# Stick-breaking attention: heads in pairs, laid between half groups of the query and key projection

## What was changed

- Queries and keys are projected alternately (query unit, key unit), each unit in two halves of 128 columns. Five halves run before the first scores; the other eleven are issued between the pairs of heads.
- Heads go in pairs. The score matmuls of a pair, one on partitions 0 to 63 and one on 64 to 127, are issued next to each other, as are the two value matmuls, which write the lower and the upper 64 partitions of one bank. Tails still run head by head, now for the pair before.
- The scratch of the softplus and of the weights has four buffers in place of three.
- The output product is in another order: the first half of the contraction for one column block is issued before the last heads are through, and the rows of the first twelve heads are kept in other tiles (`sb_out`).
- VectorE and ScalarE split the remaining units between pairs instead of ahead of the heads.

```diff
-        sb_a = work[:, 6144:6144 + 3 * QB].rearrange("p (b n) -> p b n", b=3)
+        sb_a = work[:, 6144:6144 + 4 * QB].rearrange("p (b n) -> p b n", b=4)
+        sb_e = work[:, 7680:7680 + 4 * QB].rearrange("p (b n) -> p b n", b=4)
...
+        def sb_out(j, r=slice(0, S)):
+            if j < 6:
+                return hTh[:, j // 2, j % 2, r], hTl[:, j // 2, j % 2, r]
+            return xTh[:, j, r], xTl[:, j, r]
+        def sb_rows(n):
+            return wk[:, n, :] if n < 2 else acc[:, n % 2, BANK:D]
...
                 if name == "sb":
                     w_in, w_out = a["sb_w_in"][0], a["sb_w_out"][0]
                     quarters(U, w_in, 2 * D)
-                    columns(U + 4, w_in, 0, 8)
-                    quarters(U + 12, w_out)
+                    qk = col_units(w_in[:, 0:2 * D])
+                    for j in range(4):
+                        load(U + 4 + 2 * j, qk[j], 8, GW)
+                        load(U + 5 + 2 * j, qk[4 + j], 8, GW)
+                    w_out = quarter_units(w_out)
+                    for j, (h, c) in enumerate(((0, 1), (0, 0), (1, 0), (1, 1))):
+                        load(U + 12 + j, w_out[h, c], 4, BANK)
...
             def sb_stage(U, turn_second):
                 row_product(U, lambda t, c: acc[:, t, c * BANK:(c + 1) * BANK], turn_second=turn_second)
-                for j in range(8):
-                    if j >= 4:
-                        pe.wait_ge(sbs["q_kept"], j - 3)
-                    group_up(U + 4 + j, j % 4)
-                pe.wait_ge(sbs["k_kept"], 4)
-                pe.wait_ge(sbs["v_kept"], 1)
-                pe.wait_ge(masks_ready, 2)
-                def scores(h):
-                    r = slice(HD * (h % 2), HD * (h % 2) + HD)
-                    z, q, k = wk[:, h % 4, :], sb_q[r, h // 2, :], sb_k[r, h // 2, :]
-                    nc.tensor.matmul(z[:, 0:S], k[:, 0:P], q, start=True, stop=False, skip_group_check=True)
-                    nc.tensor.matmul(z[:, S:QB], k[:, P:S], q[:, P:S], start=False, stop=False,
-                                     skip_group_check=True).then_inc(sbs["z_ready"], 1)
+                def group(n, half):
+                    if half == 0:
+                        wait_unit(U + 4 + n)
+                        if n >= 4:
+                            pe.wait_ge(sbs["k_kept" if n % 2 else "q_kept"], n // 2)
+                    wh, wl = slot(whi, U + 4 + n, 8), slot(wlo, U + 4 + n, 8)
+                    c = slice(half * P, (half + 1) * P)
+                    for k in range(KD):
+                        mm = product(sb_rows(n)[:, half * S:(half + 1) * S], (wh[:, k, c], wl[:, k, c]),
+                                     (xTh[:, k, :], xTl[:, k, :]), k == 0, k == KD - 1)
+                    if half:
+                        mm.then_inc(unit_done, 1)
+                def out_tile(u, c, k0, t):
+                    wait_unit(u)
+                    wh, wl = slot(whi, u, 4), slot(wlo, u, 4)
+                    for k in range(4):
+                        mm = product(acc[:, t, c * BANK:(c + 1) * BANK], sb_out(k0 + k, slice(t * P, (t + 1) * P)),
+                                     (wh[:, k, :], wl[:, k, :]), k0 + k == 0, k0 + k == KD - 1)
+                    return mm
+                def scores(p):
+                    pe.wait_ge(sbs["q_kept"], p // 2 + 1)
+                    pe.wait_ge(sbs["k_kept"], p // 2 + 1)
+                    if p >= 2:
+                        pe.wait_ge(sbs["raw_ready"], 2 * p - 2)
+                    heads = [(wk[:, (2 * p + e) % 4, :], sb_q[HD * e:HD * e + HD, p, :], sb_k[HD * e:HD * e + HD, p, :])
+                             for e in range(2)]
+                    for z, q, k in heads:
+                        nc.tensor.matmul(z[:, 0:S], k[:, 0:P], q, start=True, stop=False, skip_group_check=True)
+                    for z, q, k in heads:
+                        nc.tensor.matmul(z[:, S:QB], k[:, P:S], q[:, P:S], start=False, stop=False,
+                                         skip_group_check=True).then_inc(sbs["z_ready"], 1)
                 def tails(h):
                     pe.wait_ge(sbs["softplus_ready"], h + 1)
-                    z, sp = wk[:, h % 4, :], hid[:, h % 3, :]
+                    z, sp = wk[:, h % 4, :], sb_e[:, h % 4, :]
                     nc.tensor.matmul(z[:, 0:S], neg_tri[:, :], sp[:, 0:S], start=False, stop=False, skip_group_check=True)
                     nc.tensor.matmul(z[:, P:S], neg_ones[:, :], sp[:, S:QB], start=False, stop=False, skip_group_check=True)
                     nc.tensor.matmul(z[:, S:QB], neg_tri[:, :], sp[:, S:QB], start=False, stop=True,
                                      skip_group_check=True).then_inc(sbs["logits_ready"], 1)
-                def values(h):
-                    j, b = h // 2, HD * (h % 2)
-                    pe.wait_ge(sbs["weights_ready"], h + 1)
-                    if j >= 2 and h % 2 == 0:
-                        pe.wait_ge(sbs["out_kept"], j - 1)
-                    o, w = acc[b:b + HD, j % 2, :], sb_a[:, h % 3, :]
-                    nc.tensor.matmul(o[:, 0:S], sb_v[:, 0, h * HD:(h + 1) * HD], w[:, 0:S], start=True, stop=False,
-                                     skip_group_check=True)
-                    nc.tensor.matmul(o[:, P:S], sb_v[:, 1, h * HD:(h + 1) * HD], w[:, S:QB], start=False, stop=True,
-                                     skip_group_check=True).then_inc(sbs["out_ready"], 1)
-                for step in range(HEADS + 5):
-                    if step < HEADS:
-                        if step >= 4:
-                            pe.wait_ge(sbs["raw_ready"], step - 3)
-                        scores(step)
-                    if 0 <= step - 3 < HEADS:
-                        tails(step - 3)
-                    if step >= 5:
-                        values(step - 5)
-                pe.wait_ge(sbs["out_kept"], PAIRS)
-                row_product(U + 12, lambda t, c: acc[:, t, c * BANK:(c + 1) * BANK], last=True)
+                def values(p):
+                    pe.wait_ge(sbs["weights_ready"], 2 * p + 2)
+                    if p >= 2:
+                        pe.wait_ge(sbs["out_kept"], p - 1)
+                    heads = [(acc[HD * e:HD * e + HD, p % 2, :], sb_a[:, (2 * p + e) % 4, :], (2 * p + e) * HD) for e in range(2)]
+                    for o, w, at in heads:
+                        nc.tensor.matmul(o[:, 0:S], sb_v[:, 0, at:at + HD], w[:, 0:S], start=True, stop=False,
+                                         skip_group_check=True)
+                    for o, w, at in heads:
+                        nc.tensor.matmul(o[:, P:S], sb_v[:, 1, at:at + HD], w[:, S:QB], start=False, stop=True,
+                                         skip_group_check=True).then_inc(sbs["out_ready"], 1)
+                halves = iter([(n, half) for n in range(8) for half in range(2)])
+                def groups(count):
+                    for _ in range(count):
+                        group(*next(halves))
+                groups(4)
+                pe.wait_ge(sbs["v_kept"], 1)
+                groups(1)
+                pe.wait_ge(masks_ready, 2)
+                behind = {0: 2, 1: 2, 2: 1, 3: 2, 4: 3}
+                for p in range(PAIRS):
+                    scores(p)
+                    if p == 5:
+                        groups(1)
+                    if p >= 1:
+                        tails(2 * p - 2)
+                        tails(2 * p - 1)
+                    if p >= 2:
+                        values(p - 2)
+                    groups(behind.get(p, 0))
+                    if p == 6:
+                        pe.wait_ge(sbs["out_kept"], PAIRS // 2)
+                        out_tile(U + 12, 1, 0, 0)
+                out_tile(U + 12, 1, 0, 1).then_inc(unit_done, 1)
+                tails(HEADS - 2)
+                tails(HEADS - 1)
+                values(PAIRS - 2)
+                values(PAIRS - 1)
+                for t in range(T):
+                    pe.wait_ge(sbs["out_kept"], PAIRS - 1 + t)
+                    mm = out_tile(U + 13, 0, 0, t)
+                mm.then_inc(unit_done, 1)
+                for t in range(T):
+                    for c in range(2):
+                        mm = out_tile(U + 14 + c, c, 4, t)
+                        if t == T - 1:
+                            mm.then_inc(unit_done, 1)
+                    if t == 0:
+                        mm.then_inc(result, 1)
             def attention(name, sm, qT, kT, v, between):
...
                 A(hTh[:, 1].rearrange("p k s -> p (k s)"), wk[:, 3, :], ACT.Copy).then_inc(ple_s["high"], 1)
             def sb_stage(U):
-                for j in range(12):
-                    if j >= 8:
-                        act.wait_ge(unit_done, U + j + 1)
-                        A(sb_k[:, 2 * (j - 8):2 * (j - 7), :].rearrange("p j s -> p (j s)"), wk[:, j - 8, :],
-                          ACT.Copy).then_inc(sbs["k_kept"], 1)
-                    split_to(min(U + RING + j + 1, U + 16))
+                def keep_k(j):
```

(91 more changed lines are left out.)

## The computation

```python
def stick_breaking_attention(h, w_in, w_out):      # S=256, D=1024, 16 heads of 64
    qkv = (h @ w_in).reshape(b, s, 3, SB_HEADS, SB_HEAD_DIM)
    q, k, v = qkv[:, :, 0], qkv[:, :, 1], qkv[:, :, 2]
    ...
        z = jnp.einsum('bqhd,bkhd->bhqk', qb, k).astype(jnp.float32) * scale
        mask = k_idx[None, :] < q_idx[:, None]
        sp = jnp.where(mask, jax.nn.softplus(z), 0.0)
        tail = lax.cumsum(sp, axis=sp.ndim - 1, reverse=True) - sp
        log_a = jax.nn.log_sigmoid(z) - tail
        a = jnp.where(mask, jnp.exp(log_a), 0.0).astype(v.dtype)
        return jnp.einsum('bhqk,bkhd->bqhd', a, v)
    ...
    return merge_blocks(o) @ w_out
```

## The kernel as it stood

| | us |
|---|---|
| time, median of 3 | 1708.21 (1708.05 to 1710.14) |
| time of the profiled execution | 1704.36 |
| its span | 1702.6 |
| TensorE matmuls busy in the span | 1644.1 (97%) |
| VectorE busy | 957.6 (56%) |
| ScalarE busy | 773.1 (45%) |
| TensorE's mean granted clock over the span | 0.986 of full speed |

### Profiler output for the unedited kernel

How to read it: one execution, slowest core, us unless ns; L and a number is a source line. 1 busy time by engine, 2 the same in 40 slices (tenths; PEclk the granted TensorE clock), 3 DMA queues, 4 the chain that set the end, 5 groups by cost and what they waited for, 6 DMA issues and landing times.

```text
span 1702.6 us, 24305 instructions
## 1 busy us (share of the span) xinstructions
PE 1644.1 (97%) x10586; PEld 1487.0 (87%) x10586; DVE 957.6 (56%) x1052; ACT 773.1 (45%) x944; POOL 44.9 (3%) x119
## 2 busy tenths in 40 slices
PE   7999998999999999999999999998999999999998
PEld 7899897689999999987899998987999877889986
DVE  5545555445445555468655444576555667765556
ACT  5443444444434543456644344434444445544442
POOL 1000000100000000001000000000000001000000
PEclk9999998899999999999999999999999999999999
DMA  7555555026555465533356554446656442366552
GB/s 236 198 198 174 173 165 195 1 97 213 186 187 187 149 217 178 195 95 109 125 189 208 184 187 144 129 149 190 214 181 201 165 162 101 113 222 198 185 192 74
DMA packets 187864, 283.57 MB, mean 167 GB/s; under 512 B 5687, under 2 KB 142510, under 8 KB 187630
## 3 DMA queue, kind: packets, MB, share of 16 engines
q1 hardware_dynamic: 184702, 271.29, 48.3%
q0 software_dynamic: 3056, 10.73, 2.0%
HBM read 280.46 MB, written 1.05 MB: 165 GB/s over the span
## 4 chain that ended last, share of the span: by engine, by line
PE 85%; DVE 8%; ACT 3%; DMA 2%; issue 1%; SPq 0%; POOL 0%; DVEq 0%; ACTq 0%
PE wk L564 13%; PE wk L565 13%; PE wk L566 13%; PE acc L564 13%; PE acc L565 13%; PE acc L566 13%; DVE weights_low L1526 3%; ACT weights_high L1176 1%; DMA weights_raw<-mlp_w_up_dram 1%; PE wk L802 1%; DMA weights_raw<-ffn_w_in_dram 1%; PE wk L794 1%; DVE x_rows L1980 0%; PE wk L589 0%; PE acc L814 0%
## 5 line engine op out<-in xcount | busy, mean ns | idle before, releaser
L1526 DVE TENSOR_TENSOR weights_low<-weights_raw,weights_high 128x2048 fp32r<-128x2048 f32 (+1 forms) x258 | 586.1, 2275 | 515.8 <-ACT weights_high L1176 515.7
L1176 ACT ACTIVATE weights_high<-weights_raw 128x2048 fp32r<-128x2048 f32 (+1 forms) x258 | 489.3, 1899 | 244.0 <-PE acc L566 78.8
L564 PE MATMUL wk<-turned_high,weights_high 128*128 128x256 f32 x1936 | 549.3, 284 | 0.6 <-DVE weights_low L1526 0.6
L565 PE MATMUL wk<-turned_low,weights_high 128*128 128x256 f32 x1936 | 548.7, 283 | 0.0
L566 PE MATMUL wk<-turned_high,weights_low 128*128 128x256 f32 x1936 | 548.7, 283 | 0.0
L564 PEld LDWEIGHTS wk<-turned_high,weights_high 128*128 128x128 f32 x1936 | 372.3, 192 | 3.8 <-issue 1.3
L565 PEld LDWEIGHTS wk<-turned_low,weights_high 128*128 128x128 f32 x1936 | 372.3, 192 | 2.5
L566 PEld LDWEIGHTS wk<-turned_high,weights_low 128*128 128x128 f32 x1936 | 372.3, 192 | 0.0
L564 PE MATMUL acc<-weights_high,hidden_high 128*128 128x512 f32 x616 | 241.8, 393 | 7.2 <-DVE hidden_low L1648 7.2
L565 PE MATMUL acc<-weights_low,hidden_high 128*128 128x512 f32 x616 | 241.1, 391 | 0.0
L566 PE MATMUL acc<-weights_high,hidden_low 128*128 128x512 f32 x616 | 240.3, 390 | 0.0
(11 more groups left out here) (290 smaller groups left out, 1116.6 us busy)
## 6 DMA issues: line engine op xcount, KB each, us to landing
weights_raw<-ffn_w_in_dram SPq DMA_DIRECT2D x88, 1024.0 KB, 5.1
weights_raw<-ffn_w_out_dram SPq DMA_DIRECT2D x44, 1024.0 KB, 4.8
weights_raw<-mlp_w_up_dram SPq DMA_DIRECT2D x32, 1024.0 KB, 5.5
weights_raw<-mlp_w_down_dram SPq DMA_DIRECT2D x32, 1024.0 KB, 4.9
weights_raw<-sb_w_in_dram SPq DMA_DIRECT2D x12, 1024.0 KB, 5.1
weights_raw<-a_w_in_dram SPq DMA_DIRECT2D x12, 1024.0 KB, 5.2
weights_raw<-ple_w_gate_dram SPq DMA_DIRECT2D x8, 1024.0 KB, 5.0
weights_raw<-sb_w_out_dram SPq DMA_DIRECT2D x4, 1024.0 KB, 5.1
```

What stands on the lines that cost most here:

```text
L564: nc.tensor.matmul(dst, lh, rh, start=first, stop=False)
L565: nc.tensor.matmul(dst, lh, rl, start=False, stop=False)
L1176: A(part(whi, u), part(raw, u), ACT.Copy).then_inc(high_ready, 1)
L1526: V.tensor_tensor(part(wlo, u), part(raw, u), part(whi, u).bitcast(F32), ALU.subtract).then_inc(unit_ready, 1)
```

## On the chip

The edit saved 1.2% of the run time.

The changed kernel takes 1687.58 us (median; 1686.99 to 1688.71) against 1708.83 us, 21.2 us less; the ratio is 0.9876, 95% interval 0.9859 to 0.9893. In a second comparison it took 1686.26 against 1704.45, 18.2 us less, ratio 0.9891 (0.9872 to 0.9910). Both lie inside the forecast range of 1685 to 1702, on the fast side of 1693. The kernel before was measured again in each comparison (medians of 1708.83, 1705.41 and 1704.45 us), so a time is to be held against the one given beside it.

What follows compares the result with a forecast made beforehand. TensorE was taken to bound the stage, held back by the heads' waits and lowered clock. The terms 14.3 + 4 - 3 gave 15 us off, 1693 us, range 1685 to 1702.

Steps and rivals of the forecast that it cites:

- Idle stretches and a lowered clock cost 14.3 us: Heads stage, last projection to first output matmul: filled waits and full clock let 16 heads take 43.4 us, not 57.7.
- 3.4 us of waiting for the last softplus: End of the heads stage: TensorE was said to wait 3.4 us, from 331.50 to 334.88.
- The overlap is worth 4 us: Paired scores and values on different array halves: a quarter off both, 6 us, at a chance of two thirds: 4 us.
- New waits cost 3 us: Pairs 5 to 7 nearly without projection work, a key unit used once made, last pair's weights: 3 us lost.
- The path to a slower kernel: VectorE and ScalarE queues expose 3.4 us in all eight pair steps: 27 us back, near 1721 us; slower 0.05.

## Afterwards

### Why the prediction was right, and which terms were mis-sized

The main cause of the 21.2 us is twofold, and both parts stand in the stage of the heads, which is 20.7 us shorter. First, projection matmuls fill TensorE's waits and with that keep its clock: with the pairs left as they are but the projection put ahead of them again, the stage grew by 13.3 us and the kernel took 1698.2 us. Second, the matmuls of a pair run at the same time in the two halves of the array: with the two heads of a pair kept apart by tails, and all else as changed but the order of the last tails and values, the stage grew by 8.0 us and the kernel took 1691.9 us. Up to 1.5 of these 8.0 us are tails, which in the changed kernel stand next to each other too.

- **"Idle stretches and a lowered clock cost 14.3 us" was right as a sum, not in its parts.** The forecast set 16 heads x 2.71 us at full clock against 57.7 us of stretch. Undoing the interleaving gave 13.3 us, net of the waits that were left. That the clock belongs to the idle stretch is shown apart: in the kernel before, with useless matmuls in its first wait of 5 us and nothing else changed, the granted clock over 290 to 310 rose from 0.55 to 1.00 and the stage lost 7.3 us. The forecast also named 3.4 us of waiting for the last softplus. That was a misreading: it is the way of the chain through VectorE and ScalarE from 331.50 to 334.88, and TensorE had other heads' tails and values to do in that time. It was idle for 0.82 us of it:

```profile
334.88 0.70 PE L802 MATMUL wk<-hidden,minus_lower 128*128 128x256 f32 x2 [0.82 <-DVE hidden L1696]
```

  In all it was idle for 8.9 us from 283 to 341. With the 7.3 us for the clock that is 16.2; the first four scores, which took 0.42 us a head and not 0.85, give 1.7 of it back, which leaves 14.5.
- **"The overlap is worth 4 us" was the mis-sized term.** The forecast took a quarter off scores and values at a chance of two thirds, since it held that no row showed such an overlap. The runs showed a full half: 0.85 us for the scores of two heads, which one head took before, and 0.81 for the values, 13.0 us over eight pairs. With 1.5 us more for tails that now follow one another, a pair step takes 3.61 in place of 5.42 us, 14.5 us over eight pairs. The run with the heads kept apart puts its net worth at 8.0: two of the sixteen pair products stayed adjacent in it (1.7 us), and in the changed kernel the shorter head work leaves 2.8 us of waits and 1.5 us of lowered clock that the longer work had covered.
- **The evidence was there.** The window from 283 to 290 of the kernel before shows TensorE busy for 1.68 us with sixteen instructions; those are the scores of the first four heads, which stand next to each other while the pipeline fills. That is 0.42 us a head against 0.85 in the steady part. In the timeline of the kernel before:

```profile
283.63 0.71 PE L794 MATMUL wk<-work 64*128 64x256 f32 x4 [0.69 <-ACT work L1321]
284.17 0.40 PE L795 MATMUL wk<-work 64*128 64x128 f32 x4
284.39 0.70 PE L794 MATMUL wk<-work 64*128 64x256 f32 x4
284.82 0.49 PE L795 MATMUL wk<-work 64*128 64x128 f32 x4
```

  Each row "x4" holds two heads and begins 0.76 us before the next pair of heads. The forecast read the window for its idle time alone.
- **"New waits cost 3 us" was too little.** They are 4.97 us, and the lowered clock behind the longest of them costs another 1.5: the last values and the first six output matmuls take 3.80 us, and 2.31 at full clock. Half of the waits is one, 2.43 us ahead of the last values. The trace names VectorE's last `turned_low` as its end, but that output belongs to a pair that these values do not wait for; what they need are the masks of GpSimd, which end at 322.43, and the kept output of the sixth pair, which ends at 322.14. Both were held up by a weight split on VectorE: with the split moved behind the last pair, the wait fell to 0.99 us and the stage by 2.7.
- **A term put at nothing** is the cutting into pieces. With their waits taken off, the last 456 projection matmuls take 63.7 us in seven pieces where they took 62.7 in one, and the 96 of the output, with the slow clock's share off too, 23.3 in three pieces where they took 22.6: 1.7 us.
- **The sum.** 14.3 + 14.5 - 5.0 - 1.5 - 1.7 = 20.6, against 20.7 in the stage. The forecast had 14.3 + 4 - 3 = 15. The mis-sized terms lay on opposite sides, the overlap by more. That the time still fell into the range, 2.6 us from its fast end, is in part luck: had the overlap been mis-sized alone, 14.3 + 14.5 - 3 = 25.8 us off would have given some 1682 us, outside it.
- **The path to a slower kernel** (3.4 us between scores and tails exposed in every pair step) did not appear while projection matmuls lay between the pairs: the waits ahead of tails were 0.38 us at most. It started from the misread 3.4 us. With the projection taken out from between the pairs TensorE waited 13.1 us, but only once ahead of tails (5.9 us); the other 7.2 us were waits ahead of scores, the longest of them (4.08) behind a weight split in VectorE's queue. So the queues with their splits do hold TensorE up, by less and at another place than the forecast had it, and the interleaving keeps that away.

On the overlap, the Trainium skill says the same in "TensorE: Matmul & The Clock Gate", section "Part 3: Packing small matmuls — row/col tiling": matmuls with few rows or columns, placed in different parts of the array, run concurrently. This case's trace agrees, at a factor of 2 for 64 rows and for 64 columns in plain fp32 (0.85 and 0.81 us for two heads).

On the masks, the Trainium skill's page "SBUF — State Buffer" has it, in the section "SBUF: two separate sides", that a VectorE operation with two SBUF inputs and a GpSimd operation that reads SBUF don't share their port: the second waits for the first to end. The traces agree: the split has two such inputs and ends at 321.80, and a mask that takes 0.40 to 0.57 us elsewhere took 1.87 and ended at 322.07. With the two heads kept apart, one took 1.55 us and again ended 0.27 us after the split.

### What to carry to other kernels

Where matmuls use half of the rows or columns, look for a place in the trace where two of them already stand next to each other, and read the rate there before any estimate: here the first four scores told the whole rate. Count an idle stretch of TensorE of several us twice, once for itself and once for the slower clock behind it; useful work from a neighbouring product fills it. Read an engine's idle time from that engine's own rows: a piece of the chain of waits on two other engines lasted 3.4 us here, and TensorE was idle for 0.82 of it. Don't book all of the matmul time that a change takes away: of 14.5 us, 7.4 reached the stage without projection work between the pairs and 8.0 with it; most of the rest went into waits. The two parts of this change hardly touched each other, for the interleaving brought 12.7 us with the heads kept apart and 13.3 with them paired.

### What the runs showed of the hardware that was not expected

- The overlap doesn't need alternation in the program. With both matmuls of one head issued ahead of those of the other, the records have the second head's first matmul 0.01 us behind the first head's first and ahead of its second, and the pair takes the same time (0.86 against 0.85 us).
- Matmuls on half of the array overlap fully, by rows and by columns alike: 0.85 and 0.81 us for two heads, 0.85 and 0.80 for one when a product over the whole array stands between.
- Idle stretches of 5.93, 5.07 and 4.08 us were each followed by a lowered clock, as was one of 2.43 us behind a stretch with several shorter waits (0.71 over the next 4 us); stretches of 0.73, 0.99 and 1.59 us were not. Added matmuls without use made a kernel shorter: the stage by 7.3 us.
- A mask on GpSimd that takes 0.40 to 0.57 us elsewhere took 1.87 and 1.55 us where a weight split on VectorE lay over it, and ended 0.27 us after the split both times.
